# Three quarters of the ssm input u with the weights stationary and 512 tokens moving, turned back by transposes

**Profile.** One profiled execution on the slowest core, in us unless ns is written; L12 is line 12 of the kernel. 1 busy time (PEld: TensorE's weight loads), 2 busy tenths in 40 slices (PEclk: granted clock), 3 DMA queues, 4 the chain that ended last, 5 costly groups with the idle time before them and its releaser, 6 DMA issues.

```text
span 286.8 us, 5492 instructions; the slowest of 8 cores (280.6 to 286.8 us)
## 1 busy us (share of the span) xinstructions
PE 256.2 (89%) x2168; PEld 158.6 (55%) x2168; DVE 159.2 (56%) x262; ACT 85.6 (30%) x140; POOL 153.9 (54%) x325
## 2 busy tenths in 40 slices
PE   0799799999999999999998898999999999898670
PEld 0377475865944947568644832855989844232110
DVE  0677686793010399669952995306994149920004
ACT  0846588613122200821001203435400160030300
POOL 0588888999999999999999599000000000000000
PEclk9999999999999999999999999999999999999995
DMA  6999999895859469397889979999989999999942
GB/s 157 297 330 330 317 344 346 274 259 170 286 136 313 142 189 297 132 301 258 246 267 306 321 188 317 332 329 329 351 246 298 327 349 286 368 331 326 322 182 73
DMA packets 21962, 78.66 MB, mean 274 GB/s; under 512 B 2608, under 2 KB 2736, under 8 KB 21936
## 3 DMA queue, kind: packets, MB, share of 16 engines
q1 hardware_dynamic: 21488, 77.87, 85.4%
q10 hardware_dynamic: 448, 0.45, 0.5%
HBM read 77.78 MB, written 0.52 MB: 273 GB/s over the span
## 4 chain that ended last, share of the span: by engine, by line
PE 62%; DMA 25%; DVE 7%; ACT 2%; issue 2%; DVEq 0%; SPq 0%; ACTq 0%
PE psum L1050 29%; DMA w_raw<-weights 18%; PE psum L1035 10%; PE psum L1082 9%; DMA b_nat<-b_in 7%; PE psum L1086 5%; PE psum L1182 2%; PE psum L1170 2%; DVE prod L856 1%; DVE halves L858 1%; DVE state L890 1%; PE psum L1108 1%; ACT w_hi L563 1%; PE psum L1153 1%; PE psum L1147 1%
## 5 line engine op out<-in xcount | busy, mean ns | idle before, releaser
L1050 PEld LDWEIGHTS psum<-w_hi,hx 128*128 128x128 f32 x512 | 63.3, 193 | 13.1 <-issue 7.5
L1050 PE MATMUL psum<-w_hi,hx 128*128 128x256 f32 x512 | 67.1, 288 | 3.4 <-ACT w_hi L563 3.4
L1082 PE MATMUL psum<-w_raw,h_own 128*32 128x512 f32 x256 | 42.1, 612 | 9.1 <-DMA w_raw<-weights 9.1
L812 DVE TENSOR_TENSOR w_lo<-w_raw,w_hi 128x1024 fp32r<-128x1024 f32 x16 | 20.8, 1306 | 48.4 <-ACT w_hi L563 48.3
L1035 PE MATMUL psum<-w_raw,h_own 128*64 128x512 f32 x192 | 44.3, 600 | 1.4 <-DMA w_raw<-weights 1.4
L1050 PE MATMUL psum<-w_lo,hx 128*128 128x256 f32 x256 | 33.8, 284 | 0.0
L1050 PEld LDWEIGHTS psum<-w_lo,hx 128*128 128x128 f32 x256 | 32.0, 192 | 0.1
L1086 PE MATMUL psum<-w_raw,h_halo 128*32 128x512 f32 x128 | 32.0, 607 | 0.0
L856 DVE TENSOR_TENSOR prod<-v_sb,b_nat 128x512 f32<-128x512 f32 x16 | 18.6, 1204 | 16.8 <-ACT v_sb L636 14.5
L563 ACT ACTIVATE w_hi<-w_raw 128x1024 fp32r<-128x1024 f32 x16 | 16.9, 1056 | 36.2 <-DMA w_raw<-weights 36.2
L1035 PEld LDWEIGHTS psum<-w_raw,h_own 128*64 128x64 f32 x192 | 12.5, 136 | 25.6 <-issue 20.6
(11 more groups left out here) (182 smaller groups left out, 362.9 us busy)
## 6 DMA issues: line engine op xcount, KB each, us to landing
w_raw<-weights SPq DMA_DIRECT2D x136, 512.0 KB, 10.2
xs<-window SPq DMA_DIRECT2D x8, 512.0 KB, 16.7
b_nat<-b_in SPq DMA_DIRECT2D x1, 512.0 KB, 19.7
c_nat<-c_in SPq DMA_DIRECT2D x1, 512.0 KB, 9.6
x_res<-own SPq DMA_DIRECT2D x1, 512.0 KB, 15.6
g_post<-norm_post_g SPq DMA_DIRECT2D x2, 256.0 KB, 15.3
result<-x_res SPq DMA_DIRECT2D x2, 128.0 KB, 2.5
result<-x_res ACTq DMA_DIRECT2D x2, 128.0 KB, 2.9
```

The costliest lines, as they stand in the source:

```text
L812: tt(w_lo[BUFFER[i]][:, :], w_raw[BUFFER[i]][:, :], w_hi[n % HI][:, :].bitcast(F32), sub).then_inc(w_lo_ready, 1)
L1050: ins = pe.matmul(psum[:, U_BANK + t // 2, t % 2 * UN:(t % 2 + 1) * UN], hx[:, k, h_part, t * P:(t + 1) * P], (lo if w_part else hi)[:, c ...
L1082: pe.matmul(psum[at:at + QTOK, bank, :], h_own[:, k, q * QTOK:(q + 1) * QTOK], raw[:, h * N:(h + 1) * N], start=k == 0, stop=k == KT - 1)
```

**Starting point.**

- time, median of 3 runs: 292.83 us (292.55 to 295.05)
- span of the profiled execution, slowest core: 286.8 us
- spans of the eight cores: 280.6 to 286.8 us
- TensorE matmuls busy: 256.2 us, 89% (2168 instructions)
- TensorE weight loads busy: 158.6 us, 55%
- VectorE, ScalarE, GpSimd busy: 159.2, 85.6, 153.9 us
- DMA: 78.66 MB, mean 274 GB/s
- matmuls of u (L1050), 768: 67.1 + 33.8 us busy
- share of the chain that ended last: TensorE 62%, DMA 25%, VectorE 7%

**Computes.**

```python
def reference(x, ...):                       # x [1, 512, 2048]
    h = rms_norm(x, norm_pre_g)
    proj = h @ w_in                          # [2048, 4*1024 + 2*1024]
    b_gate, c_gate, v, z_conv = jnp.split(proj[..., :4 * D_CONV], 4, axis=-1)
    u, z_ssm = jnp.split(proj[..., 4 * D_CONV:], 2, axis=-1)
    y_conv = b_gate * causal_dwconv(c_gate * v, conv_w, conv_b) * silu(z_conv)
    y_ssm = s5_branch(u, ...) * silu(z_ssm)  # 64 groups of 16 channels, 64 complex states each
    mix = jnp.concatenate([y_conv, y_ssm], axis=-1)
    return x + rms_norm(mix @ w_out, norm_post_g)

def s5_branch(u, ...):                       # state_t = lambda * state_(t-1) + B u_t, in each group
    y = gelu(Re(C state_t) + d_skip * u)
    return y * sigmoid(y @ w_glu + b_glu)
```

**Change tried.** For the quarters 0, 1 and 2 the operands of the matmul change places: 128 channels of the weights are stationary and the 512 tokens move. Each unit has 24 matmuls in place of 48, and u comes out with channels on the partitions. ScalarE copies it unscaled to `u_raw` (two copies of 128x512), which lies over both `tokens` buffers; two new jobs to a quarter ("uP") turn it back with eight 128x128 transposes, and ScalarE takes these out of PSUM with the scales as before. The fourth quarter and the order of the units are as they were. Left out below: lines of the two order tables that are only wrapped anew.

```diff
 UW = 1024
 UQ = 4
 UN = DS // QUARTERS
-U_PRODUCTS = [(h, w, c, t) for h, w in ((0, 0), (1, 0), (0, 1)) for c in range(UQ) for t in range(NTILE)]
+KINDS = ((0, 0), (1, 0), (0, 1))
+U_PRODUCTS = [(h, w, c, t) for h, w in KINDS for c in range(UQ) for t in range(NTILE)]
 U_STEP = len(U_PRODUCTS) // UQ
+UT_PRODUCTS = [(h, w, c, m) for h, w in KINDS for c in range(UQ) for m in range(JQ)]
+UT_STEP = len(UT_PRODUCTS) // UQ
+TURNED = (0, 1, 2)
 CHUNKS = ("c", "v", "b", "zc", "zs")
 COL = {"b": 0, "c": DC, "v": 2 * DC, "zc": 3 * DC, "u": 4 * DC, "zs": 4 * DC + DS}
 U_AT = (1, 5, 8, 13, 18, 23, 31, 38, 47, 52, 63, 77, 88, 91, 92, 93)
...
 _JOBS = [
...
+    (26, "uP", (0, 0), 0), (27, "uP", (0, 1), 1), (29, "uT", 0, 0), (38, "halo", 0, 1), (38, "turn", "c", 0),
...
+    (61, "lam", (1, 2), 2), (62, "lam", (1, 3), 0), (63, "uP", (1, 0), 1), (64, "uP", (1, 1), 0),
...
+    (94, "lam", (2, 3), 3), (94, "turn", "b", 0), (107, "y", 1, 1), (109, "turn", "zc", 2), (114, "uP", (2, 0), 2),
+    (115, "uP", (2, 1), 1), (119, "v", (2, 0), 3), (119, "v", (2, 1), 0), (119, "uT", 2, 1), (119, "lam", (3, 0), 2),
...
 ACT_ORDER = (
...
+    ("pad", 1), ("root", 0), ("bT", 2), ("bT", 3), ("decay", 0), ("hi", 4), ("u", 0), ("uP", (0, 0)), ("uP", (0, 1)),
...
+    ("lam", (1, 1)), ("lam", (1, 2)), ("u", 1), ("lam", (1, 3)), ("uP", (1, 0)), ("uP", (1, 1)), ("chunk", 1),
...
+    ("hi", 11), ("turn", "zc"), ("u", 2), ("uP", (2, 0)), ("uP", (2, 1)), ("v", (2, 0)), ("v", (2, 1)), ("uT", 2),
...

     r_tm = region(2 * N * 4)
     tokens = [place(f"tokens{s}", [P, N], F32, r_tm + s * N * 4)[0] for s in range(2)]
+    u_raw, _ = place("u_raw", [P, JQ, SEQ], F32, r_tm)
     square_sum, _ = place("square_sum", [P, SEQ], F32, r_tm + N * 4)
     r_cv = region(2 * JT * CONV_ROWS * 4)
     c_sb, n = place("c_sb", [P, JT, CONV_ROWS], F32, r_cv)
...
     job_taken = [sem(f"job_taken{s}") for s in range(len(JOB_BANK))]
     tokens_ready = sem("tokens_ready")
     u_taken, u_zeroed = sem("u_taken"), sem("u_zeroed")
+    u_raw_taken = sem("u_raw_taken")
     tables_ready, powers_ready, state_ready = sem("tables_ready"), sem("powers_ready"), sem("state_ready")
     u_shared, bu_ready, bu_taken = sem("u_shared"), sem("bu_ready"), sem("bu_taken")
     sig_ready, glu_biased, glu_ready = sem("sig_ready"), sem("glu_biased"), sem("glu_ready")
...

             act.wait_ge(units_done, LAST[f"u{r}"] + 1)
             act.wait_ge(norms_ready, 1)
+            if r in TURNED:
+                for what, n in ACT_ORDER[:ACT_ORDER.index(("u", r))]:
+                    if what == "chunk":
+                        await_made(act, "turn", TOKEN_CHUNKS[n])
+                for m in range(JQ):
+                    act.activation(u_raw[:, m, :], psum[:, U_BANK + m, :], ACT.Copy).then_inc(u_raw_taken, 1)
+                return
             if r:
                 await_made(act, "v", (r - 1, 1))
                 await_made(act, "uT", r - 1)
             src = psum[:, U_BANK:U_BANK + 2, :].rearrange("p b (t n) -> p (b t) n", n=UN)
-            if r == QUARTERS - 1:
-                for t in range(2):
-                    act.activation(u_prior[:, t, :], src[:, t, :], ACT.Copy, scale=stats[:, 4, t:t + 1]).then_inc(u_taken, 1)
-                return
-            for t in range(NTILE - 1):
+            for t in range(2 if r == QUARTERS - 1 else NTILE - 1):
                 act.activation(u_prior[:, t, :], src[:, t, :], ACT.Copy, scale=stats[:, 4, t:t + 1]).then_inc(u_taken, 1)
-            t = NTILE - 1
-            act.activation(u_prior[0:OWN, t, :], src[0:OWN, t, :], ACT.Copy,
-                           scale=stats[0:OWN, 4, t:t + 1]).then_inc(u_taken, 1)
-            act.activation(u_own[OWN:, :], src[OWN:, t, :], ACT.Copy,
-                           scale=stats[OWN:, 4, t:t + 1]).then_inc(u_taken, 1)
+            if r < QUARTERS - 1:
+                t = NTILE - 1
+                act.activation(u_prior[0:OWN, t, :], src[0:OWN, t, :], ACT.Copy,
+                               scale=stats[0:OWN, 4, t:t + 1]).then_inc(u_taken, 1)
+                act.activation(u_own[OWN:, :], src[OWN:, t, :], ACT.Copy,
+                               scale=stats[OWN:, 4, t:t + 1]).then_inc(u_taken, 1)

         def take_chunk(n):

...
             if n >= 2:
                 await_made(act, "turn", TOKEN_CHUNKS[n - 2])
             await_taken(act, "rows", 0)
+            for what, r in ACT_ORDER[:ACT_ORDER.index(("chunk", n))]:
+                if what == "u" and r in TURNED:
+                    await_made(act, "uP", (r, 1))
             src, dst = psum[:, CHUNK_BANK[n % 2], :], tokens[n % 2][:, :]
             if n < 2:
                 act.activation(halo_tokens[n][:, :], psum[:, HALO_BANK[n], :], ACT.Copy,
...
                 c, jh = divmod(which, 2)
                 act.activation(b_all[:, 4 * jh:4 * jh + 4, c, :], bank.rearrange("p (j m) -> p j m", j=4),
                                ACT.Copy).then_inc(taken, 1)
+            elif what == "uP":
+
+                r, half = which
+                if r and half == 0:
+                    await_made(act, "v", (r - 1, 1))
+                    await_made(act, "uT", r - 1)
+                src = bank.rearrange("p (t n) -> p t n", n=UN)
+                for t in range(2 * half, 2 * half + 2):
+                    rows = slice(0, OWN) if t == NTILE - 1 else slice(0, P)
+                    ins = act.activation(u_prior[rows, t, :], src[rows, t % 2, :], ACT.Copy, scale=stats[rows, 4, t:t + 1])
+                if half:
+                    ins = act.activation(u_own[OWN:, :], src[OWN:, 1, :], ACT.Copy, scale=stats[OWN:, 4, t:t + 1])
+                ins.then_inc(taken, 1)
             elif what == "uT":

                 src = bank[:, 0:JQ * OWN].rearrange("p (j t) -> p j t", j=JQ)
...
     def _(pe):
         def await_u(r):

-            if r < QUARTERS - 1:
-                pe.wait_ge(u_taken, (r + 1) * (NTILE + 1))
-            else:
-                pe.wait_ge(u_taken, r * (NTILE + 1) + 2)
-                pe.wait_ge(u_shared, 3)
+            if r in TURNED:
+                pe.wait_ge(u_raw_taken, (r + 1) * JQ)
+            else:
+                plain = [n for n in range(r + 1) if n not in TURNED]
+                pe.wait_ge(u_taken, sum(2 if n == QUARTERS - 1 else NTILE + 1 for n in plain))
+                if r == QUARTERS - 1:
+                    pe.wait_ge(u_shared, 3)
+
+        def await_prior(r):
+
+            if r in TURNED:
+                for half in range(2):
+                    await_taken(pe, "uP", (r, half))
+            else:
+                await_u(r)

         def unit(i, step):
             name, k, part = unit_of(i)
...
             else:
                 pe.wait_ge(w_loaded[BUFFER[i]], 16 * FILL[i])

+            def await_lo():
+                pe.wait_ge(w_lo_ready, U_AT.index(i) + 1)
+
             def halves(bank, left, first, last):

                 for h in range(2):
...
                 hi, lo = w_hi[U_AT.index(i) % HI], w_lo[BUFFER[i]]
                 if part == 0 and step == 0 and r:
                     await_u(r - 1)
-                for h_part, w_part, c, t in U_PRODUCTS[step * U_STEP:(step + 1) * U_STEP]:
-                    k = UQ * part + c
-                    if t == 0 and r < 2 and w_part == 0:
-                        pe.wait_ge(h_ready if h_part else h_hi_ready, k + 1)
-                    if w_part and c == 0 and t == 0:
-                        pe.wait_ge(w_lo_ready, U_AT.index(i) + 1)
-                    ins = pe.matmul(psum[:, U_BANK + t // 2, t % 2 * UN:(t % 2 + 1) * UN], hx[:, k, h_part, t * P:(t + 1) * P],
-                                    (lo if w_part else hi)[:, c * UN:(c + 1) * UN],
-                                    start=k == 0 and not h_part and not w_part and t % 2 == 0,
-                                    stop=k == KT - 1 and w_part == 1 and t % 2 == 1)
-                    if (h_part, c, t) == (1, UQ - 1, NTILE - 1):
-                        ins.then_inc(w_hi_read, 1)
+                if r in TURNED:
+                    for h_part, w_part, c, m in UT_PRODUCTS[step * UT_STEP:(step + 1) * UT_STEP]:
+                        k = UQ * part + c
+                        if m == 0 and r < 2 and w_part == 0:
+                            pe.wait_ge(h_ready if h_part else h_hi_ready, k + 1)
+                        if w_part and c == 0 and m == 0:
+                            await_lo()
+                        at = c * UN + m * P
+                        ins = pe.matmul(psum[:, U_BANK + m, :], (lo if w_part else hi)[:, at:at + P], hx[:, k, h_part, :],
+                                        start=k == 0 and not h_part and not w_part, stop=k == KT - 1 and w_part == 1)
+                        if (h_part, c, m) == (1, UQ - 1, JQ - 1):
+                            ins.then_inc(w_hi_read, 1)
+                else:
+                    for h_part, w_part, c, t in U_PRODUCTS[step * U_STEP:(step + 1) * U_STEP]:
+                        k = UQ * part + c
```

(49 more changed lines are left out.)

**Predicted.** TensorE was taken to bound most changed units, DMA the later ones. 7.8 us saved less 2.6 of transposes and 1 of waits left TensorE 4 us less; with part reaching the end, 290.0 us, 2.8 less; range 286.8 to 293.4 us.

**After the run.** Change in run time: +1.2%.

The changed kernel takes 296.43 us (296.08 to 298.53), the kernel before 292.92 us (292.55 to 295.05) beside it: ratio 1.0123, interval 1.0082 to 1.0165. It is slower, by 3.5 us, and lies outside the forecast range of 286.8 to 293.4 us. Executions of one kernel on one chip fall on two levels, the slower one with a lower granted clock on one die or both, and times are of the upper level unless the text gives the clocks.

What follows compares the result with a forecast made beforehand.

Steps and rivals of the forecast that it cites:

- the sum: TensorE over the first three quarters: 7.8 us saved against 2.6 us of transposes and 1 us of waits, 4 us less.
- The saving of a unit: Each u unit of the first three quarters: 5.95 us becomes 5.3, 0.65 us saved, 7.8 us in twelve units.
- The turning: TensorE in the first three quarters: 24 added transposes at 0.44 us for four, 2.6 us, and 1 us of waits.
- Waits for ScalarE's raw copies: TensorE waiting for the copies of raw u: perhaps 0.3 us in each of three quarters, 1 us.
- What reaches the end: Ring slots come free about 2 us sooner when the DMA-bound part begins; later units may pass another half to one microsecond.
- the limit behind 145 us: The later units run beside a DMA that is the limit, at 98% from 170 to 190 us, alternating with TensorE.
- The way to the other side: ScalarE's queue and new turns hold TensorE one to two microseconds a quarter, matmuls at 248 ns: about 296 us; slower, 0.12.
- the rival: Follow-up theory, not in the prediction: stretches at a granted clock of 0.81 on all eight cores are the loss; no chance given.

**Why the prediction was wrong.**

The measured cause: turning raw u back costs TensorE more than the wide matmuls give, and little of what they give reaches the end. Alone, the raw copies and 24 transposes made the kernel 1.65% slower (interval 1.22 to 2.09), 4.8 us; alone, the wide matmuls made it 0.22% faster (0.52% faster to 0.09% slower), 0.6 us. The difference, 4.2 us, agrees with the 3.5 us of the whole change (1.23%, interval 0.82 to 1.65). In TensorE's own time the forecast had 7.8 us saved and 3.6 spent; the traces show 3.4 saved and 5.3 spent, so the sum had the wrong sign before any question of what reaches the end.

Point by point:

- **The saving of a unit, forecast as 0.65 us, was 0.28.** The sum put 220 ns on a matmul of 512 columns, on the ground that 128-wide weight loads set the 124 ns of the 256-column ones and would hide behind 512. The 220 ns itself came from another kind of matmul, two 64-wide ones side by side. Measured are 5.67 us for 24, 236 ns each, against 5.95 for 48. From 256 to 512 columns a matmul grows by 112 ns, so 124 ns are 112 for the columns and 12 that don't grow with them. Halving the number of matmuls saves these 12 ns 24 times, 0.29 us. Doubling the columns behind the same weight load nearly doubled the spacing, so the columns set the 124 ns and not the loads. Twelve units give 3.4 us, not 7.8. This is the first step that failed, and with 4.4 us the larger.
- **The turning, forecast as 2.6 us of transposes and 1 us of waits, was 5.3.** Between the starts of u units it added 2.30, 1.33 and 1.68 us in the three quarters. The price of a job, 0.44 us for four transposes, was read where they follow full-width matmuls of u. The new jobs follow units 32 or 64 wide, and there four take 0.59, six times, 3.5 us. The trace of the kernel before has such a set too, in a place like the new ones, with the lone unit before it at 1.84 us (88.29 less 86.45):

```profile
86.45 1.00 PE psum L1082 x8
87.44 0.84 PE psum L1086 x4
88.29 0.59 PE psum L1170 x4
88.87 1.41 PE psum L1082 x10
```

The rest of the 5.3 us is mostly what the job interrupts. In the first quarter it stands between units of 32-wide matmuls, whose last four, the halo products, fill only two of the array's four groups of 32 columns; in a run of four units the next one runs beside them, 1.32 us a unit. A unit with a job behind it has nothing there and took 1.82. Two such units cost 1.1 us. A lone 64-wide unit lost 0.12 us (1.01 for four matmuls where sixteen in a run take 3.58), and 0.26 us in the third quarter is the wait below. Moving both jobs behind one unit, with the same transposes, left the 32-wide units in twos at 1.37 us each and took 1.1 us off the first quarter, 0.4 off the third, and 2.0 us off the span at equal clock (294.3 for 296.2 us on six cores, the kernel before 292.2). The Trainium skill, page "TensorEngine Tiling (Array Packing)", section "Key Properties", states that changing the tiling mode drains the TensorE. The trace agrees for the transposes: behind narrower matmuls four, eight and twelve take 0.59, 1.03 and 1.46 us, behind full-width ones 0.44, 0.87 and 1.31, always about 0.15 us less. The larger loss, 0.5 us for each lone 32-wide unit, is not that: two units in front of the same change of width lose hardly any of it.

- **Waits for ScalarE's raw copies** were forecast at 0.3 us in each of three quarters. In the first two there are none; in the third TensorE was idle for 0.26 us at full clock, where the chain passes through the copy at 190 us. This part was smaller than forecast.
- **What reaches the end, forecast as 2 us by 145 us and another half to one behind it.** Of the wide matmuls' saving, the first four units gave nothing (they wait for x), the next five brought 1.2 us by the tenth unit, at 138 us. At the twelfth, 179 us, 0.1 was left, and 0.8 at the end. Between them weights arrive at 322 GB/s in either kernel, TensorE stood longer for VectorE's sums to the state (1.75 us on one core, 0.60 in the kernel before), and on four of six cores its clock then fell to half, which cost that core 1.5 us. How much of the lead each of the three took is open. A loss goes through: with the turning alone the kernel was 4.0 us late at the tenth unit and 3.8 at the twelfth. The prediction named the limit behind 145 us, but let all of the lead pass it.
- **The way to the other side was named, with nearly the right time (296 us), but for another reason, so its nearness is luck.** It had ScalarE's queue hold TensorE one to two microseconds a quarter, and matmuls at 248 ns. The matmuls were at 236, ScalarE held nothing but those 0.26 us; what took 1.3 to 2.3 us a quarter was the jobs' own length and the runs of units that they cut.

The granted clock was the rival. In the changed kernel's profiled run the mean of the cores was 0.948 to 0.978, against 0.979 to 0.995 before, with three stretches or more at 0.81 on each core. Two stretches of one core, clock third from the end:

```profile
140.00:156.00 16.00, 16.00 (x73) 7.50 (x68) 9.82 (x35) 0.69 (x1) 14.52 (x53) 1.00 0.96 272
158.00:171.00 13.00, 12.76 (x58) 8.63 (x58) 12.65 (x14) 2.36 (x5) 9.11 (x8) 0.81 0.97 314
```

The twelfth u unit at 0.81 took 6.16 us from its first to its last matmul where it takes 5.35 at full clock, so this is real work lost on the cores and stretches it hits. Part of it is paid out of waits: from the eleventh to the twelfth unit four cores lost 3.5 to 3.8 us of clock, but their idle time there fell from 2.5 to 3.2 us to 0.4 to 1.3, and the stretch took 24.0 to 25.5 us for 23.8 to 24.9. The Trainium skill, page "TensorE: Matmul & The Clock Gate", section "Part 1: The HAM clock gate", states that a peak-current limiter takes a whole die to 13/16 of its clock. The trace of the changed kernel agrees, with 0.81 on all cores of a die at about the same times; but in the profile of the wide matmuls alone it held from 168 us on two cores of a die (mean clocks 0.909 and 0.910) and not on the other two (0.989 and 0.994), so by the measurement it need not be the whole die.

With the changed kernel and the one before side by side on a chip where both had the same clocks, 0.914 and 0.916, the change still cost 4.0 us; and the turning alone cost 4.8 us in three executions at clocks of 0.979 to 0.996. How much of the 3.5 us of the result is clock stays open: the three timed executions of the kernel before have no clocks on record, and its profile is of a faster one, of about 288.6 us. With clocks of 0.97 or more the same kernel took 288.4 to 289.9 us on another chip, so the 292.6 to 295.1 us beside the result may themselves hold stretches of lower clock; that isn't shown.

The early loss, 1.8 us by the fourth unit, is partly open as well. In the changed kernel six of eight cores fell to half clock near 35 us, after TensorE had been idle for 2.8 us behind x (1.8 before); a unit there took 6.7 to 8.2 us for 5.35. The same fall is seen on one core of the kernel before, and on three with the turning alone. The wide matmuls alone, with it on five cores, were 0.3 us late at that unit. With the first quarter left as it was and only the later ones changed, the kernel was 0.9 us late there, before anything of the change had run; so about half of the 1.8 us is scatter between profiles.

**What to carry to other kernels.**

Price a small job by what it costs where it stands, not by its kind's time elsewhere: look at what runs before and after it, and find a set of the same kind in such a place in the trace before. Set such jobs together, and so that they leave overlapping units in whole groups. When an operand swap halves the number of matmuls at the same total of columns, only the part of each that doesn't grow with its length is saved; read that part from two lengths of the same kind of matmul before counting on more. Where TensorE waits for several others behind the change, don't count a lead ahead of it as won, but count a loss as whole. And before two profiles are compared, see that each belongs to the times beside it: here the profile of the kernel before was of an execution some 4 us faster.

**What the runs showed of the hardware.**

- A stream of fp32r matmuls, each with its own 128x128 weights, ran at 124 ns for 256 columns and 236 ns for 512. The records of the weight loads are 188 to 192 ns long, more than the 124 ns from one to the next, so a record is not the time that a load holds the array.
- Units of eight and four 32-wide float32 matmuls, the four on two of the four column groups, overlap: 5.29 us for four units in a row, 2.74 for two, 1.82 for one alone between full-width transposes.
- Full-width float32 transposes took 0.44 us for four and 1.31 for twelve behind full-width matmuls, and 0.59, 1.03 and 1.46 us for four, eight and twelve behind narrower ones.
- The granted clock had a level of 0.81 beside full and half. On one chip it held on all cores from some point between 157 and 174 us to near the end in both profiles, and on two cores of one of them nearly throughout, with a span of 315 us where the other six had 295 to 298.
- Where TensorE was idle for some us behind x or VectorE, half clock followed on some cores and not on others; eight matmuls in it took 3.38 us for 1.89.
